# Keying transposed activations by 512-column block, and four key buffers with the value loads on ScalarE's DMA queue

### What does this kernel compute?

```python
def decoder_layer(x, ...):
    y, ... = parallel_mixer(rms_norm(x, norm_mix), ...)      # conv module + gated DeltaNet
    x = x + y
    x = x + memory_attend(rms_norm(x, norm_mem_q), mem_k, mem_v, w_mq, w_mo)
    x = x + swiglu(rms_norm(x, norm_ffn), w_gate, w_up, w_down)

def memory_attend(h, mem_k, mem_v, w_mq, w_mo):
    q = (h @ w_mq).reshape(bsz, seq, MEM_HEADS, MEM_HD)      # 4 heads of 256
    s = jnp.einsum('blhd,bmhd->bhlm', q, mem_k) * (MEM_HD ** -0.5)
    pr = jax.nn.softmax(s, axis=-1)
    o = jnp.einsum('bhlm,bmhd->blhd', pr, mem_v)
    return o.reshape(bsz, seq, MEM_HEADS * MEM_HD) @ w_mo
```

### What does the change do?

The key of a transposed activation tile becomes a pair of tile and 512-column block, for the evictions that write it and the matmuls that read it. The number of key buffers in the decode attention goes from two to four, and the value loads are issued from ScalarE's queue and no longer from SyncE's.

```diff
@@ norm_pass
+            dk_ = (dkey, col0 // 512)
             if i % 2 == 0:
                 P.act(lambda e: e.activation(out=dstT[:, :, col0:col0 + n], in_=pv3[:, :, 0:n], func=AF.Copy),
-                      r=[PK(bank)], w=[dkey])
+                      r=[PK(bank)], w=[dk_])
...
@@ readers of hT, mT and hT4, for instance
             mm8(ba, lambda kc: wsl[0][:, kc, c * 128:(c + 1) * 128], lambda kc: hT[:, kc, t0:t0 + n], n,
-                ["hT", ("wsl", 0)])
+                [("hT", t0 // 512), ("wsl", 0)])
...
                         mm8(bg, lambda kc: wg[sl][:, kc, cc * 128:(cc + 1) * 128],
-                            lambda kc: hT4[:, kc, t0:t0 + n], n, ["hT4", ("wg", sl)])
+                            lambda kc: hT4[:, kc, t0:t0 + n], n, [("hT4", t0 // 512), ("wg", sl)])
...
@@ decode attention
-    Kt2 = [A.t([128, 1024], F32, "Kt%d" % i) for i in range(2)]
+    Kt2 = [A.t([128, 1024], F32, "Kt%d" % i) for i in range(4)]
...
             for mt in range(2):
-                P.dma(Vt[:, mt, :], V.cmv[s, mt * 128:(mt + 1) * 128, :], w=[vk], tag="Vt%d" % (s % 3))
+                P.dma(Vt[:, mt, :], V.cmv[s, mt * 128:(mt + 1) * 128, :], w=[vk], tag="Vt%d" % (s % 3), q="act")
...
             for mt in range(2):
                 kti = s * 2 + mt
-                Kt = Kt2[kti % 2]
-                kk = ("Kt", kti % 2)
-                P.dma(Kt[:, :], V.cmk[s, mt * 128:(mt + 1) * 128, :], w=[kk], tag="Kt%d" % (kti % 2))
+                Kt = Kt2[kti % 4]
+                kk = ("Kt", kti % 4)
+                P.dma(Kt[:, :], V.cmk[s, mt * 128:(mt + 1) * 128, :], w=[kk], tag="Kt%d" % (kti % 4))
```

More of the change, by code:

```diff
@@ L439, in _build_nc @@
         b = 2 + t % 2
-        mm8(b, lambda kc: hT[:, kc, t * 128:(t + 1) * 128], lambda kc: wsl[2][:, kc, 0:8], 8, ["hT", ("wsl", 2)])
+        mm8(b, lambda kc: hT[:, kc, t * 128:(t + 1) * 128], lambda kc: wsl[2][:, kc, 0:8], 8, [("hT", t // 4), ("wsl", 2)])
         P.act(lambda e, t=t, b=b: e.activation(out=btok[:, t, :], in_=ps[b][:, 0:4], func=AF.Exp, scale=-1.0),
@@ L454, in _build_nc @@
         b = 2 + half
-        mm8(b, lambda kc: wsl[2][:, kc, half * 4:half * 4 + 4], lambda kc: hT[:, kc, T:TT], NS, ["hT", ("wsl", 2)],
+        mm8(b, lambda kc: wsl[2][:, kc, half * 4:half * 4 + 4], lambda kc: hT[:, kc, T:TT], NS, [("hT", 4), ("wsl", 2)],
             mrows=4)
@@ L491, in _build_nc @@
             mm8(ba, lambda kc: wsl[0][:, kc, c * 128:(c + 1) * 128], lambda kc: hT[:, kc, t0:t0 + n], n,
-                ["hT", ("wsl", 0)])
+                [("hT", t0 // 512), ("wsl", 0)])
             mm8(bb, lambda kc: wsl[1][:, kc, c * 128:(c + 1) * 128], lambda kc: hT[:, kc, t0:t0 + n], n,
-                ["hT", ("wsl", 1)])
+                [("hT", t0 // 512), ("wsl", 1)])
             sg = sig[bi % 2]
@@ L644, in S0 @@
                     mm8(b, lambda kc: wsl[sl][:, kc, hh * 128:(hh + 1) * 128], lambda kc: hT[:, kc, t0:t0 + n], n,
-                        ["hT", ("wsl", sl)])
+                        [("hT", t0 // 512), ("wsl", sl)])
                     if bi < 4:
@@ L785, in _build_nc @@
         mm8(b, lambda kc: hT[:, kc, t * 128:(t + 1) * 128], lambda kc: wsl[2][:, kc, 0:512], 512,
-            ["hT", ("wsl", 2)])
+            [("hT", t // 4), ("wsl", 2)])
         P.act(lambda e, t=t, b=b: e.activation(out=zs[:, t, :], in_=ps[b][:, 0:512], func=AF.Silu), r=[PK(b)],
@@ L791, in _build_nc @@
         mm8(b, lambda kc: wsl[2][:, kc, hh * 128:(hh + 1) * 128], lambda kc: hT[:, kc, T:TT], NS,
-            ["hT", ("wsl", 2)])
+            [("hT", 4), ("wsl", 2)])
         P.act(lambda e, hh=hh, b=b: e.activation(out=zsT[:, hh, :], in_=ps[b][:, 0:NS], func=AF.Silu), r=[PK(b)],
@@ L1209, in build_rest @@
                                                                rhs=wk[:, kc, :], start=(kc == 0), stop=(kc == 7)),
-                         r=["mT", wkk], w=[PK(b)])
+                         r=[("mT", 0), wkk], w=[PK(b)])
                 P.act(lambda e, b=b, half=half: e.activation(out=mo_f[:, half * 512:(half + 1) * 512],
@@ L1249, in build_rest @@
             mm8(b, lambda kc: wv[:, kc, cc * 128:(cc + 1) * 128], lambda kc: hT3[:, kc, t0:t0 + n], n,
-                ["hT", "wq", "wq2"])
+                [("hT", t0 // 512), "wq", "wq2"])
             P.act(lambda e, b=b, c=c, n=n, t0=t0: e.activation(out=qa[:, c, t0:t0 + n], in_=ps[b][:, 0:n],
@@ L1496, in build_rest @@
                         mm8(bg, lambda kc: wg[sl][:, kc, cc * 128:(cc + 1) * 128],
-                            lambda kc: hT4[:, kc, t0:t0 + n], n, ["hT4", ("wg", sl)])
+                            lambda kc: hT4[:, kc, t0:t0 + n], n, [("hT4", t0 // 512), ("wg", sl)])
                         mm8(bu, lambda kc: wu[sl][:, kc, cc * 128:(cc + 1) * 128],
-                            lambda kc: hT4[:, kc, t0:t0 + n], n, ["hT4", ("wu", sl)])
+                            lambda kc: hT4[:, kc, t0:t0 + n], n, [("hT4", t0 // 512), ("wu", sl)])
                         sg = sgf[bi % 2]
```

### What does the profiler show before the change?

How to read it: one execution, slowest core, us unless ns; L and a number is a source line. 1 busy time by engine, 2 the same in 40 slices (tenths; PEclk the granted TensorE clock), 3 DMA queues, 4 the chain that set the end, 5 groups by cost and what they waited for, 6 DMA issues and landing times.

```text
span 2826.6 us, 30487 instructions; the slowest of 8 cores (2810.7 to 2826.6 us)
## 1 busy us (share of the span) xinstructions
PE 1724.0 (61%) x9552; PEld 992.7 (35%) x9552; DVE 1022.9 (36%) x2283; ACT 691.2 (24%) x1495; POOL 389.3 (14%) x663
## 2 busy tenths in 40 slices
PE   2588616656855445555437485443347799939994
PEld 1233202222444334434323244333334344424442
DVE  3311244434355555552223317622322322241223
ACT  4211145534433333332000334200000211141011
POOL 1000001000011111110011200000001283507250
PEclk9998858767855555555558687555557899969997
DMA  6200002100000000001345500223221393618361
GB/s 167 42 1 1 1 0 39 16 0 1 6 1 1 1 1 1 1 1 56 84 109 140 93 1 1 90 96 111 91 89 30 47 120 40 86 60 103 36 80 61
DMA packets 133325, 134.39 MB, mean 48 GB/s; under 512 B 22158, under 2 KB 115982, under 8 KB 133135
## 3 DMA queue, kind: packets, MB, share of 16 engines
q0 software_dynamic: 87552, 51.44, 14.5%
q1 hardware_dynamic: 45615, 81.01, 8.7%
HBM read 168.57 MB, written 16.37 MB: 65 GB/s over the span
## 4 chain that ended last, share of the span: by engine, by line
PE 48%; DVE 19%; ACT 11%; issue 10%; DMA 10%; POOL 1%; DVEq 1%; SPq 1%; ACTq 0%; POOLq 0%
PE ps L68 48%; DMA Kt<-cmk 3%; DMA S<-sdel 2%; ACT njunk L68 2%; ACT sfl L68 2%; ACT Y L68 2%; DVE prod L68 2%; DMA xin<-x_p 1%; DVE msm L68 1%; DVE o_sb L68 1%; DVE diag L68 1%; DVE nxn L68 1%; DVEq L170 1%; DVE x L68 1%; DVE pbf L68 1%
## 5 line engine op out<-in xcount | busy, mean ns | idle before, releaser
L68 PE MATMUL ps<-hT,wsl 128*128 128x512 bf16 (+2 forms) x848 | 186.4, 373 | 2.4 <-DVE gtmp L68 1.9
L68 PE MATMUL ps<-hT,wg 128*128 128x512 bf16 (+1 forms) x880 | 176.8, 341 | 9.1 <-ACT sgf L68 7.2
L68 PE MATMUL ps<-hT,wu 128*128 128x512 bf16 (+1 forms) x880 | 173.9, 337 | 0.0
L68 PE MATMUL ps<-wdn,aT 128*128 128x512 bf16 (+1 forms) x748 | 162.8, 379 | 6.2 <-DVE aT L68 4.1
L68 DVE TENSOR_TENSOR aT<-ps,sgf 128x512 bf16<-128x512 f32 (+1 forms) x110 | 64.6, 588 | 264.0 <-PE ps L68 254.0
L68 PE MATMUL ps<-idb,nxn 128*128 128x128 bf16 (+1 forms) x424 | 51.6, 298 | 169.5 <-DVE nxn L68 87.9
L68 PE MATMUL ps<-pS,Vt 128*128 128x1 f32 x352 | 76.5, 352 | 123.0 <-ACT pS L68 123.0
L68 PE MATMUL ps<-upad,diag 128*128 128x512 bf16 x496 | 119.0, 405 | 52.4 <-DVE diag L68 52.4
L68 POOL DMA_DIRECT2D wg<-w_gate x192 | 103.1, 632 | 337.8 <-PE ps L68 269.3
L68 ACT ACTIVATE sgf<-ps 128x512 f32<-128x512 f32 (+1 forms) x110 | 56.6, 515 | 343.4 <-PE ps L68 343.4
L68 DVE TENSOR_TENSOR x<-ps,x 128x512 f32<-128x512 f32 (+1 forms) x102 | 70.4, 690 | 175.0 <-PE ps L68 175.0
(11 more groups left out here) (308 smaller groups left out, 3138.5 us busy)
## 6 DMA issues: line engine op xcount, KB each, us to landing
xin<-x_p SPq DMA_DIRECT2D x32, 512.0 KB, 3.9
Kt<-cmk SPq DMA_DIRECT2D x32, 512.0 KB, 6.3
Vt<-cmv SPq DMA_DIRECT2D x22, 512.0 KB, 4.1
wdn<-w_down POOLq DMA_DIRECT2D x88, 128.0 KB, 5.6
wg<-w_gate POOLq DMA_DIRECT2D x160, 64.0 KB, 3.6
wu<-w_up POOLq DMA_DIRECT2D x160, 64.0 KB, 3.3
S<-sdel SPq DMA_DIRECT2D x32, 256.0 KB, 2.9
y_p<-x SPq DMA_DIRECT2D x16, 512.0 KB, 2.6
```

Of the source, the lines that this page charges most:

```text
L68: fn = lambda e, name_=name_, a_=a_, k_=k_: getattr(e, name_)(*a_, **k_)
```

### How fast was the old version?

| what | value |
|---|---|
| time, median of 3 runs | 2825.93 us (2823.86 to 2829.18) |
| the profiled execution: its own time / span of its slowest core | 2828.1 us / 2826.6 us |
| TensorE busy | 1724.0 us (61%) |
| VectorE busy | 1022.9 us (36%) |
| ScalarE busy | 691.2 us (24%) |
| mean rate of all DMA | 48 GB/s |

### Did it help?

Run time went down by 3.0%.

| what | before | after |
|---|---|---|
| time, median | 2825.93 us | 2744.14 us (9 runs) |
| ratio after / before, with its 95% interval | | 0.9704 (0.9693 to 0.9715) |
| the profiled execution: its own time / span of its slowest core | 2828.1 us / 2826.6 us | 2745.5 us / 2743.9 us |
| one turn of the decode attention, products to products, on that core | 21.2 to 22.7 us, mean 21.66 | 15.06 us |
| first products to last value matmuls, median of the 8 cores | 324.7 us | 241.2 us |

In some executions the cores of one die, or of both, run at a lower clock; the ratio leaves those runs out, and takes more runs of the kernel before than the three above, so it is not the quotient of the two medians. The stage times of the last row are differences of first and last start, taken for each core.

The account below looks back on a forecast made before the run. The prediction saw each decode attention turn as a closed ring exposing a key transfer of about 6 us. It summed 2826 - 85 (decode attention) - 4 (block keys) = 2737 us, range 2722 to 2756.

Parts of the forecast that it names:

- The depth: Decode attention: with four key buffers and values on ScalarE's queue, keys go out up to two samples ahead, landing in time.
- the first turns: Start of the decode attention: a gain of about 2 us, beside the 83 us of the later turns.
- the thirteen turns: Decode attention turns with value matmuls ahead of their products: 6.4 us less each, 83 us in all.
- the second queue's rate: Rival from the experiments, no chance given: two queues move the decode attention's data faster, so keys land in time.
- The issues that ScalarE took over: Decode attention: value load issues, 0.80 us a turn, fall where ScalarE waits for the scores and cost nothing.
- The block keys: Norm passes: only the wait for the last eviction goes, 1.05 us ahead of the FFN; about 4 us for five passes.
- The way to a slower end: Lower TensorE clock costs the FFN about 60 us, slower transfers lose half the gain: about 2845 us; slower 0.03.

### Why was the prediction right?

The forecast was 2737 us (2722 to 2756), a gain of 89 us; measured were 2744.14 us at a ratio of 0.9704 (0.9693 to 0.9715), a gain of 83.6 us.

**The cause.** The forecast said that in the decode attention a value load which waits for the value matmuls holds up the key load behind it on the same queue, so that the key transfer is exposed in every turn. That is the cause of the gain, and it was shown from both sides. With the value loads alone moved to ScalarE's queue (two key buffers) the ratio was 0.9720 (0.9699 to 0.9741). With one queue, two buffers and only the order turned, values behind keys, it was 0.9707 (0.9690 to 0.9725). Four key buffers alone gave 1.0017 (0.9991 to 1.0042).

**What the forecast left open.** It took the queue and the four buffers together ("keys are issued up to two samples ahead"). The depth is not needed. Two half-sample buffers let a key load go out after the first products of the turn before, 13.43 us ahead of its use, and its landing took a median of 4.4 us in the run that turned only the order. What four buffers may add is small and lies in the first turns: from the first products to the first value matmuls it was 21.55 and 21.75 us in the two kernels with four key buffers, and 22.0 to 23.35 us in the four with two (medians of the eight cores). The Trainium skill says in "Perfetto Trace Analysis", Optimization Strategy, that consistent bubbles on the engine that should be saturated "can mean there isn't enough SBUF/PSUM for the next tile to be allocated (buffer count, tile sizes)". Here TensorE stood idle for 12.4 to 14.0 us ahead of the value matmuls in every one of the thirteen turns, and the run with twice the key buffers shows that the count of key buffers was not the reason. SyncE's own waits in the kernel before named it, 254.8 us for TensorE in 13 waits: its queue stood at a value load whose buffer was still being read. The count of value buffers, three, was not varied; whether a fourth would have let the value loads go out in time is not shown.

**Nor is it the second queue's rate.** The median time from key issue to landing was 6.1 to 6.5 us before, by core; 3.8 to 4.6 us with the full change; 3.5 to 3.7 us with the value queue moved alone; and 3.6 to 4.4 us with one queue and the other order. So keys that no longer go out right behind the values land sooner on one queue too, and what the second queue may add to that is not needed: the turn is 15.06 us in all three. The Trainium skill says in "DMA: Bandwidth & Descriptors", Issuing engines are not separate DMA queues, that issuing from several engines "will only save the time on the sequencer it takes to initiate the DMA". The runs agree in so far as the whole gain came with one queue too. On the saving they show more: the issues took 0.80 us a turn, but what the second queue saved was the wait of the load behind them, 6.6 us a turn.

**The sum, term by term.** The forecast put a turn at 21.4 to 22.0 us before and 15.0 to 15.4 after. The first reading was too narrow: on the profiled core the turns ran from 21.2 to 22.7 us, with a mean of 21.66 (twelve turns from 1848.47 to 2108.34 us). After the change a turn measured 15.06. The thirteen turns that have value matmuls ahead of their products were to give 83 us; from the first to the last value matmuls it was 302.3 us before and 219.4 after (medians of the eight cores), so 82.9, and 85.3 between the two slowest cores. This term held because what is left of a turn had a row for each part in the kernel before, and none of them changed: 7.39 us from products to value matmuls, 6.96 us of matmuls, and the start of the query broadcast behind them. The issues that ScalarE took over were put at no cost; they took 0.82 us a turn, and the softmax on ScalarE still starts 6.52 us after the products (1941.87 and 1935.35 us before, 1894.12 and 1887.60 after).

Two small terms were mis-sized, both too large, and they account for most of the 5 us between forecast and measurement. The first turns were put at 2 us; from the first products to the first value matmuls it was 22.55 us before and 21.75 after (medians of the eight cores), so 0.8. The block keys were put at about 4 us, 1.05 us for each of five norm passes; alone they measured 1.0001 (0.9990 to 1.0013), which leaves room for 2.8 at most. Little of the waits went: over the whole kernel TensorE waited 5.5 us for evictions into the transposed activations before and 3.9 us after (medians of the eight cores), so 1.6 us. At the first FFN matmul the wait did go. Where TensorE stood idle for 1.05 us before, the kernel after has (timeline):

```profile
2159.37 1.01 PE L68 MATMUL ps<-idb,nxn 128*128 128x128 bf16 x8 [1.40 <-DVE nxn L68]
2160.18 3.62 PE L68 MATMUL ps<-hT,wg 128*128 128x512 bf16 x8
```

From the end of the last transposes to the third group of eight matmuls it was 5.9 to 6.9 us on the eight cores before (median 6.53) and 4.3 to 5.6 us after (median 5.20). With the block keys alone the median was 5.62; without them, in the two kernels that moved the value queue alone and the order alone, 6.31 and 6.37. So the block keys keep about the whole 1.05 us there, and what is lacking to 4 us lies in the other norm passes, where only about half a microsecond of waiting went.

**The way to a slower end** that the forecast named, a lower clock in the FFN after a denser decode stage and slower transfers, did not come. (By its own terms, 2826 - 42.5 - 4 + 60, it adds up to about 2840 us and not to the 2845 given.) On the slowest cores the FFN took 500.9 us at a granted clock of 0.95 before and 502.6 us at 0.94 after (first to last stretch: stretch, length, busy time and count of each engine, granted clock, DMA share, GB/s; before, then after):

```profile
2244.40:2745.30 500.90, 446.74 (x2381) 208.38 (x2382) 126.87 (x214) 86.24 (x168) 232.23 (x440) 0.95 0.56 74
```

```profile
2160.20:2662.80 502.60, 448.04 (x2384) 208.89 (x2382) 127.83 (x215) 86.28 (x169) 232.24 (x440) 0.94 0.55 74
```

The medians of the eight cores are 501.7 and 502.2 us, and in the first 500 us of the FFN the granted clock is 0.94 or 0.95 on every core, before and after. Nor did the transfers slow down under the higher rate: 131 in place of 100 GB/s, with keys landing sooner than before.

### What carries over to other kernels?

Where a load is late although its buffer has long been free, look at what stands ahead of it in its queue: here a value load that waited for its own buffer held up the key loads behind it, 13 times and 254.8 us in all. Either order the loads so that the one with the longest wait comes last (ratio 0.9707 here), or give it a queue of its own (0.9720); more buffers for the load that is held up bought nothing (1.0017). Price such a change by the chain of work that is left in a turn (here 7.39 us from products to value matmuls, 6.96 us of matmuls, and the start of the broadcast), not by the wait that goes away: of 188.5 us of waiting for keys, 96.9 came back as a wait for TensorE. And take a difference of a few tenths of a microsecond from all cores: at the start of the FFN the slowest core after against the slowest core before gives a gain of 0.43 us, and the medians of the eight cores give 1.33.

### What did the runs show of the hardware that was not expected?

The same 512 KB key load landed in a median of 6.3 us when the key loads were issued 0.9 us behind the start of two value loads, and in 4.4 us when they were issued 2.3 us behind it on the same queue (slowest cores). In that run the two key loads of a sample were also issued further apart, over 3.31 us in place of 0.85, so how much each of the two gaps gives is not shown. ScalarE's queue took two value issues in 0.82 us, as SyncE's did in 0.80 us, and ScalarE's work in the turn did not move.
